# Parts 0 and 1 of x and of the first projection loaded singly in a decoder layer on eight cores

**Trace summary.** The page is one execution under the profiler, slowest core; times in us unless marked ns, Lnnn a source line. Parts: engine busy times, 40 slices in busy tenths (PEclk is TensorE's granted clock), DMA queues, the critical chain, the costliest instruction groups (busy, mean ns, idle before and its releaser), DMA issues.

```text
span 221.8 us, 2892 instructions; the slowest of 8 cores (209.8 to 221.8 us)
## 1 busy us (share of the span) xinstructions
PE 208.4 (94%) x1167; PEld 129.8 (59%) x1167; DVE 72.3 (33%) x135; ACT 73.2 (33%) x142; POOL 45.3 (20%) x50
## 2 busy tenths in 40 slices
PE   5499999999999899999999998998999999999991
PEld 2199988889999796653535335432333334666650
DVE  0388988925656333504211013032200000000004
ACT  2556697334546445633461123004012112100000
POOL 2135999991082004400000000000000000000000
PEclk9999888888888888888888888886888899999997
DMA  6999999999995979999999999999999999980001
GB/s 156 266 324 342 332 358 322 347 344 347 341 303 198 278 260 289 315 352 297 297 325 338 347 346 344 332 355 341 346 347 344 346 343 352 337 302 32 0 0 47
DMA packets 9966, 64.28 MB, mean 290 GB/s; under 512 B 1113, under 2 KB 1369, under 8 KB 3042
## 3 DMA queue, kind: packets, MB, share of 16 engines
q1 hardware_dynamic: 9808, 63.97, 86.3%
q10 hardware_dynamic: 146, 0.13, 0.2%
HBM read 63.84 MB, written 0.26 MB: 289 GB/s over the span
## 4 chain that ended last, share of the span: by engine, by line
PE 89%; DVE 4%; DMA 4%; ACT 1%; issue 1%; DVEq 0%; SPq 0%; ACTq 0%
PE bank L1022 31%; PE bank L978 29%; PE bank L1072 13%; DMA raw_loads<-in_xw 4%; PE bank L973 3%; DVE weight_parts L747 2%; PE bank L1171 2%; PE bank L1197 2%; PE bank L1181 2%; PE bank L1275 1%; PE bank L1218 1%; ACT weight_parts L549 1%; PE bank L1239 1%; PE bank L1246 1%; PE bank L1167 1%
## 5 line engine op out<-in xcount | busy, mean ns | idle before, releaser
L978 PE MATMUL bank<-weight_parts,x_t 128*128 128x288 f32 (+1 forms) x168 | 34.9, 371 | 0.0
L747 DVE TENSOR_TENSOR weight_parts<-raw_loads,weight_parts 128x1024 fp32r<-128x1024 f32 (+2 forms) x25 | 30.4, 1239 | 13.6 <-ACT weight_parts L549 13.5
L978 PEld LDWEIGHTS bank<-weight_parts,x_t 128*128 128x128 f32 x168 | 31.3, 220 | 3.1
L549 ACT ACTIVATE weight_parts<-raw_loads 128x1024 fp32r<-128x1024 f32 (+2 forms) x25 | 23.0, 937 | 17.5 <-PE bank L978 9.5
L1022 PE MATMUL bank<-raw_loads,h_t 128*64 128x512 f32 x80 | 20.5, 660 | 0.0
L978 PE MATMUL bank<-x_t,weight_parts 128*128 128x384 f32 x96 | 20.3, 368 | 0.0
L882 DVE BATCH_NORM_STATS2 bn_statistics<-bank 128x6 f32<-128x256 f32 x2 | 0.9, 432 | 58.8 <-PE bank L1072 58.8
L978 PEld LDWEIGHTS bank<-x_t,weight_parts 128*128 128x128 f32 x96 | 19.3, 218 | 0.7
L1022 PE MATMUL bank<-raw_loads,x_own 128*64 128x512 f32 x64 | 18.0, 704 | 0.0
L973 PE MATMUL bank<-weight_parts,x_own_parts 128*128 128x384 f32 (+1 forms) x32 | 10.7, 420 | 3.2 <-DVE weight_parts L747 3.2
L666 ACT ACTIVATE deviation<-deviation,eps 128x1 f32<-128x1 f32 x2 | 0.6, 296 | 38.8 <-DVE deviation L890 38.8
(11 more groups left out here) (187 smaller groups left out, 274.3 us busy)
## 6 DMA issues: line engine op xcount, KB each, us to landing
raw_loads<-in_w SPq DMA_DIRECT2D x32, 1024.0 KB, 20.8
late_raw_loads_of_ring<-in_w SPq DMA_DIRECT2D x12, 1024.0 KB, 18.3
late_raw_loads_of_x<-in_w SPq DMA_DIRECT2D x4, 1024.0 KB, 17.1
late_raw_loads_of_values<-in_w SPq DMA_DIRECT2D x4, 1024.0 KB, 18.9
raw_loads<-in_xw SPq DMA_DIRECT2D x4, 512.0 KB, 10.6
late_raw_loads_of_keys<-in_w SPq DMA_DIRECT2D x2, 1024.0 KB, 18.0
raw_loads<-in_xw SPq DMA_DIRECT2D x2, 672.0 KB, 15.4
raw_loads<-in_w SPq DMA_DIRECT2D x1, 768.0 KB, 21.8
```

The source lines that it names most:

```text
L549: ins = nc.scalar.activation(high, src, copy)
L747: nc.vector.tensor_tensor(dst, src, high.bitcast(F32), ALU.subtract).then_inc(signal, 1)
L978: ins = nc.tensor.matmul(out_, stationary(s), moving(m), start=first and n == 0, stop=last and n == 2)
```

**Timings so far.**

| | us |
|---|---|
| median of 3 runs | 224.37 (223.94 to 224.74) |
| profiled execution, its time | 223.98 |
| its span, the slowest core (1) | 221.8 |
| spans of the eight cores | 209.8 to 221.8 |
| TensorE busy (matmul) on that core | 208.4 |
| VectorE, ScalarE, GpSimd busy | 72.3, 73.2, 45.3 |
| mean granted TensorE clock, cores 0 to 7 | 0.842 0.853 0.851 0.852 0.937 0.918 0.851 0.851 |
| HBM read | 63.84 MB, 289 GB/s over the span |

**Task.**

```
proj = x @ w_in
q_a, kv_a, k_r, qkv_d, gates = jnp.split(proj, SPLITS, axis=-1)
y_a = mla_attention(q_a, kv_a, k_r, g_q_a, w_uq, g_kv_a, w_ukv) @ w_o_mla
o_b = dilated_attention(q_d, k_d, v_d)            # of qkv_d
g = sigmoid(gates + b_gate)
mixed = (g[:, :, 0] * y_a + g[:, :, 1] * (o_b @ w_o_dil)) @ w_out
h = layer_norm(ALPHA * x + mixed, ln1_g, ln1_b)
y = layer_norm(ALPHA * h + jnp.square(jax.nn.relu(h @ w_ff1)) @ w_ff2, ln2_g, ln2_b)
```

**Modification.** Parts 0 and 1 of x and of the weights are loaded by four transfers in place of two: x 0, weights 0, x 1, weights 1. The x and the weights of a part share one place. The column constants that came behind the weights of part 1 now come behind those of part 0. Parts 2 to 7 are as before, and so is the number of groups. A place that frees after a part of weights now also has the copy of x's own rows to wait for.

```
-CARRIED = {("lora", 1): (("cols", COLS_W, 48),), ("lora", 3): (("const", CONST_W, 176),)}
+CARRIED = {("lora", 0): (("cols", COLS_W, 48),), ("lora", 3): (("const", CONST_W, 176),)}
...
-GROUPS = [[[(kind, k), (kind, k + 1)]] for k in range(0, KD, 2) for kind in ("x", "lora")]
+GROUPS = ([[[("x", k)], [("lora", k)]] for k in range(2)]
+          + [[[(kind, k), (kind, k + 1)]] for k in range(2, KD, 2) for kind in ("x", "lora")])
...
-                    if BEFORE[n][0] == "x":
+                    if BEFORE[n][0] in ("x", "lora"):
                         sp.wait_ge(xo_set, BEFORE[n][1] + 1)
```

**Estimate beforehand.** It took TensorE to bound the kernel: a start 2.0 us earlier, cut to 0.6 us at unit 2, less 0.1 to 0.3 us possible delay, leaves 0.3 to 0.6 us; 224.37 to 223.9 us, range 222.7 to 225.1 us.

**After the run.** Change in run time: -5.1%.

| | before | changed |
|---|---|---|
| median of 6 runs, us | 224.36 (223.94 to 224.99) | 212.44 (211.91 to 214.08) |
| profiled execution, us | 223.98 | 213.03 |
| spans of the eight cores | 209.8 to 221.8 | 207.1 to 210.8 |
| mean granted TensorE clock | 0.842 to 0.853 on six cores, 0.937 and 0.918 on cores 4 and 5 | 0.920 to 0.938 on all |

The ratio of the times is 0.9494, with a 95% interval of 0.9422 to 0.9566: 5.1% faster, where 0.2% was forecast and the range began at 222.7 us. Three of the six times before are those of the first table, and the records of this comparison do not name the chip or chips it ran on.

A forecast was written before the change was run, and what follows sets the result against it.

The forecast's parts named there:

- That TensorE bounds the kernel: Whole kernel: TensorE hardly idles after the first projection begins; the only long wait ahead is for the first loads.
- That the weights of part 0 land at about 7.0 us and TensorE starts at 8.7 us: Start: 616 KB needed in place of 1208 KB; with 1.7 us of splitting, TensorE starts 2.0 us earlier.
- That the gain shrinks to about 0.6 us at unit 2: First projection: unit 2, started at 16.27 us, comes forward only 0.6 us; TensorE waits over 1 us for part 2.
- The 0.1 to 0.3 us that it took off for more issues and smaller rows: Loads: two further issues and rows of 2 KB and 2.7 KB may delay what follows by 0.1 to 0.3 us.
- That 0.3 to 0.6 us reach the end: End of kernel: some 0.3 to 0.6 us of gain remain, from 224.37 us to about 223.9 us.
- the way to the other side: Pause before part 2 and later pairs hold the low rate one more unit; 1 us later, 225.3 us.
- the granted clock falls as early as before: Clause in the slower case: TensorE's clock falls no later than before; that case ends at 225.3 us.
- The rival: After TensorE's pause before part 2, one more unit at 3.6 against 1.9 us; slower by over 0.3%: chance 0.19.

The follow-up runs named there:

- the third chip: Chip of the second follow-up set; there the unedited changed kernel took 206.39 us against 206.63 us for the kernel before, ratio 0.9985.
- The second and fourth chips: Chips of the first and third follow-up sets; start put back in the changed kernel: ratios 1.0018 and 1.0032 to the kernel before (206.04 and 206.59 us).

**Why the prediction was wrong.**

The main cause of the measured 12 us is TensorE's granted clock, not the earlier start. In the profiled executions of the first comparison the clock fell to 0.81 of full at 18.5 to 19.8 us on six of eight cores of the kernel before, and on the eight cores of the changed kernel only at 141 to 146 us. In one execution of the kernel before, the cores with the early fall took 221.0 to 221.8 us and the two without it 210.4 and 209.8 us, which is near what the changed kernel's cores take (207.1 to 210.8 us). The size of the gain is so explained within the kernel before alone, with no part of the change in it.

Whether the change caused the clock to hold is not shown, and why it held stays open. In favour: the six times of each kernel lie within 1.1% of one another, on their own side. The plainest rival is that the two kernels met different states of the clock by the time or the chip they ran on: no record names the chip of that comparison, and three of its six times of the kernel before were taken ahead of it. Against a fixed link: in three further sets, on three chips, the kernel before took 206.0, 206.6 and 206.6 us, in 61 of 69 executions with nearly the full clock to the end, and there the changed kernel stood at 0.9985 (0.9948 to 1.0023) and 1.0022 (0.9992 to 1.0051) of it. So no gain of the change is seen where the clock is granted. The executions over 220 us, with a pair of cores at a mean clock of about 0.85 or less, even came with the other sign there: 6 of 40 of the kernels with the early start (the changed one 2 of 20, the same with matmuls put into its pause 4 of 20), 1 of 114 of those with the old start (the kernel before, and those with the late start or the pause alone). None of them has a trace, and this is a hint, not a finding. With the start put back in the changed kernel it took 1.0018 and 1.0032 of the kernel before, and with a pause put into the kernel before and nothing else 0.9994 and 1.0018. Early start, pause and single loads could not be told apart, because in none of the three further sets did the kernel before show its early fall.

The steps one by one:

- That TensorE bounds the kernel: true where it spends most of the time at 0.81. At the full clock the stream of weights ends it: in an execution of the changed kernel that kept the clock TensorE waits 4.6 us for the last transfers, and the chain goes back through 37.6 us of DMA. The prediction took one clock for a property of the kernel.
- That the weights of part 0 land at about 7.0 us and TensorE starts at 8.7 us: right; 6.69 and 8.40 us on core 2, and 6.7 to 8.4 us over the cores, against 9.3 to 10.9 us before.
- That the gain shrinks to about 0.6 us at unit 2 (the third of the eight parts of the first projection), behind a pause of over 1 us: right in kind. Unit 2 starts at a median of 14.7 us over the cores in place of 15.8 us, with pauses of 0 to 2.3 us. The 0.1 to 0.3 us that it took off for more issues and smaller rows came from no row, and no run shows them alone; the weights of part 2 were taken up at 13.57 us on core 2, not later than before (14.01 us on core 1).
- That 0.3 to 0.6 us reach the end: at the full clock none can be seen, and in the first comparison it is lost in the 12 us.
- **The step that failed** is an assumption under the whole sum, said only in the way to the other side: "the granted clock falls as early as before". In the first comparison it fell some 122 to 127 us later, worth 11 us at the end; the term stood at nothing, without a reason. The rows to doubt it were there: mean clocks of 0.937 and 0.918 on cores 4 and 5, beside 0.842 to 0.853 on the other six, in one execution with spans of 209.8 to 221.8 us. The two short spans are those of cores 4 and 5. No term and no rival of the prediction came from this.
- The rival (the low rate held for one more unit after the pause, and 1 us lost at the end) was seen in another form: cores 1 and 3 of the changed kernel had reached the full rate, and after the pause their clock was at half again, from 15.4 and 14.5 us to about 19 and 18 us. It did not set the end: their spans are 208.3 us, and the slowest core has 210.8.

The Trainium skill (TensorE: Matmul & The Clock Gate, section "Seeing it yourself") states that a peak-current limiter takes a whole die to 13/16 of the clock within about 5 to 20 us of a third core on it starting dense matmuls, and holds it while the load lasts. The level agrees with the trace (0.81), and so does the time of the fall in the kernel before, 18.5 to 19.8 us, after first units at 9 to 11 us. The rest differs, and the measurement decides. Cores 6 and 7 were at 0.81 while cores 4 and 5 of the same die were at 1.0. All eight cores of the changed kernel ran dense matmuls from 20 us to the first norm at about 130 us at the full clock. The six lowered cores of the kernel before had it back at 180 us with the load still on. By the rule as a mechanism of this kernel the changed one would have fallen at about 19 us too and ended near 224 us.

**What to carry to other kernels.**

Look at the clock and span of every core before costing a change: when cores with equal work differ by 5% and their clocks differ with them, that difference is a state that a change may meet or miss, and the range must reach to it. Ask what bounds the kernel at each clock, for an engine that is the bottleneck at 0.81 can wait for DMA at 1.0. And a gain that comes with another granted clock is to be measured on several chips before it is credited to the change: here a ratio of 0.9494 in one place became 0.9985 and 1.0022 in two others.

**What the runs showed of the hardware.**

- The clock fell by pairs of cores (0 and 1, 2 and 3, 4 and 5, 6 and 7), and not by dies. In the profiled execution of the kernel before, cores 4 and 5 alone kept it; in executions on the third chip one pair had spans of 208 to 211 us and the other six cores 201 to 205 us.
- In the first comparison and on the third chip the times fall into three kinds: no fall (spans of 200 to 206 us), a fall at 141 to 146 us, just behind the first norm (207 to 212 us), and a fall at 19 us (221 to 222 us; on the third chip 219 to 221 us). On the third chip the times of the falls are taken from like spans and mean clocks (0.92 to 0.94 and 0.85), since no execution with a fall has a trace there. With the fall at 19 us the full clock came back at 180 us; with the fall at 141 to 146 us it did not before the second norm. The second and fourth chips had, once or twice each, cores of 223 to 231 us with a mean clock down to 0.80.
- No rule for the fall to 0.81 came out of these traces. On the six cores of the kernel before that fell at 18.5 to 19.8 us, TensorE had reached the full rate 5 to 6 us before, at 13.1 to 14.2 us. But core 4 beside them reached it at about 17 us, and core 7 of the changed kernel at 13.4 us, and both kept it to 143 and 141 us. At the norm, three cores fell 6 to 8 us after a stretch at half rate (core 5 before, cores 2 and 4 of the changed kernel), while seven others fell at 141 to 146 us with the full clock right through the norm. What trips it stays open.
- At the start the record of the granted clock is not to be taken alone. On core 1 of the kernel before it shows 1.00 from 10.7 us on, while the first two matmuls of the projection take 1.01 us, where the same two take 0.52 us from 14.3 us on. Of the cores of the kernel before only core 0 shows the half rate in its record there (0.50 from 11 to 14 us).
- The same kernel before took 224.4 us in the first comparison and 206.0 to 206.6 us in three later sets, a difference larger than most changes make.
